# Layer 0's input is loaded twice instead of stored and read back

## The edit

In layer 0 `x` isn't written to `xs`. The tiles are loaded a second time from the input `xT`, at the points where `xs` was read back, and DVE adds the position table to them again ahead of their `out_update`; for that the table is loaded a second time, into `hb`'s last tile, once the projections have been made. What waited in layer 0 for the store of a tile now waits for DVE's last read of it (`xn`, the normalized value). Layer 1 stores and reads back as before.

```diff
         postab = msf[:, 8192:9472].bitcast(F32)
+        postab2 = hb[:, 15, :].bitcast(F32)
...
-            def spill(l, kt, c):
+            def spill(kt, c):
                 t0, W = CH[c]
                 sp.dma_start(out=d_xs[:, kt, t0:t0 + W], in_=x[:, kt, t0:t0 + W]).then_inc(s_sp[kt], 16)
 
-
-            sp.wait_ge(*blk_at(("mod", 0, 7)))
-            sp.wait_ge(*blk_at(("mod", 0, 15)))
-            for kt in (3, 4, 5, 0, 1, 6, 7, 8, 9, 10, 11, 2, 12, 13, 14, 15):
-                sp.wait_ge(DVE.sem, DVE.at("pos", kt))
-                for c in range(3):
-                    spill(0, kt, c)
             for l in range(L):
                 if l > 0:
                     for ft, c in last_order():
                         sp.wait_ge(DVE.sem, DVE.at("x", ("nm", l), ft, c))
-                        spill(l, ft, c)
+                        spill(ft, c)
+                else:
+
+                    sp.wait_ge(PE.sem, PE.at("projected", l))
+                    sp.dma_start(out=postab2, in_=d_pos).then_inc(s_par["pos"], 16)
 
                 for kt in (0, 3, 4, 5, 6, 7, 8, 9, 10, 1, 2, 11, 12, 13, 14, 15):
                     if kt == 0:
@@ -437,8 +435,9 @@
                         sp.wait_ge(PE.sem, PE.at("Y", l, 3, 4))
                     if kt == 1:
                         sp.wait_ge(PE.sem, PE.at("sumC", l, 2, 3))
-                    sp.wait_ge(s_sp[kt], 48 * (l + 1))
-                    sp.dma_start(out=x[:, kt, :], in_=d_xs[:, kt, :]).then_inc(s_x[kt], 16)
+                    if l > 0:
+                        sp.wait_ge(s_sp[kt], 48)
+                    sp.dma_start(out=x[:, kt, :], in_=(d_xs if l > 0 else d_xT)[:, kt, :]).then_inc(s_x[kt], 16)
...
+            def x_gone(l, what):
+
+                if l == 0:
+                    act.wait_ge(DVE.sem, DVE.at("xn", 0, 0, 2, lies[what][1]))
+                else:
+                    for kt in range(lies[what][0], lies[what][1] + 1):
+                        act.wait_ge(s_sp[kt], 48)
+
...
                     if c == 0 and n in (1, 2):
-                        for kt in range(lies["G%d" % (n % 2)][0], lies["G%d" % (n % 2)][1] + 1):
-                            act.wait_ge(s_sp[kt], 48 * (l + 1))
+                        x_gone(l, "G%d" % (n % 2))
...
+            def position(kt, table, loads):
+                xg = x[:, kt, 0:1024].rearrange("p (r c) -> p r c", r=16, c=64)
+                if kt < 8:
+                    tab = table[:, kt * 16:(kt + 1) * 16].unsqueeze(2).to_broadcast([128, 16, 64])
+                else:
+                    tab = table[:, 128 + (kt - 8) * 64:128 + (kt - 7) * 64].unsqueeze(1).to_broadcast([128, 16, 64])
+                v.tensor_tensor(out=xg, in0=xg, in1=tab, op=ALU.add,
+                                )._wait_ge(s_x[kt], 16 * loads).then_inc(DVE.sem, DVE.step("pos" if loads == 1 else "pos2", kt))
+
             v.wait_ge(s_par["pos"], 16)
             for kt in range(16):
-                xg = x[:, kt, 0:1024].rearrange("p (r c) -> p r c", r=16, c=64)
-                if kt < 8:
-                    tab = postab[:, kt * 16:(kt + 1) * 16].unsqueeze(2).to_broadcast([128, 16, 64])
-                else:
-                    tab = postab[:, 128 + (kt - 8) * 64:128 + (kt - 7) * 64].unsqueeze(1).to_broadcast([128, 16, 64])
-                v.tensor_tensor(out=xg, in0=xg, in1=tab, op=ALU.add,
-                                )._wait_ge(s_x[kt], 16).then_inc(DVE.sem, DVE.step("pos", kt))
+                position(kt, postab, 1)
...
-                def spilled(what):
-                    for kt in range(lies[what][0], lies[what][1] + 1):
-                        v.wait_ge(s_sp[kt], 48 * (l + 1))
+                def x_gone(what):
+
+                    if l == 0:
+                        v.wait_ge(DVE.sem, DVE.at("xn", 0, 0, 2, lies[what][1]))
+                    else:
+                        for kt in range(lies[what][0], lies[what][1] + 1):
+                            v.wait_ge(s_sp[kt], 48)
...
                     if c == 0:
                         v.wait_ge(s_x[ft], 16 * (l + 2))
+                        if l == 0:
+                            v.wait_ge(DVE.sem, DVE.at("pos2", ft))
                     v.scalar_tensor_tensor(out=x[:, ft, t0:t0 + W], in0=ps[:, ring.of("out", l, ft, c), 0:W],
                                            scalar=modc(l, 2, ft, CJ[c]), in1=x[:, ft, t0:t0 + W], op0=ALU.mult, op1=ALU.add,
                                            )._wait_ge(PE.sem, PE.at("out", l, ft, c)).then_inc(DVE.sem, DVE.step("x", key, ft, c))
                     ring.emptied("dve", DVE.n, "out", l, ft, c)
+                if l == 0:
+                    v.wait_ge(s_par["pos"], 32)
                 for ft in range(12):
+                    for k in {9: (9, 12), 10: (10, 13), 11: (11, 14, 15)}.get(ft, (ft,)) if l == 0 else ():
+                        position(k, postab2, 2)
                     for c in range(3):
```

More of the change, by code:

```diff
@@ L1099, in tanhs @@
                     if n == 0:
-                        for kt in range(lies["d%d" % d][0], lies["d%d" % d][1] + 1):
-                            act.wait_ge(s_sp[kt], 48 * (l + 1))
+                        x_gone(l, "d%d" % d)
                     else:
@@ L1150, in conv_copy @@
                     if c == 0 and j == 0:
-                        for kt in range(lies["vc"][0], lies["vc"][1] + 1):
-                            act.wait_ge(s_sp[kt], 48 * (l + 1))
+                        x_gone(l, "vc")
                     if c == 0 and j == 3:
@@ L1172, in diag @@
                     else:
-                        for kt in range(lies["dg"][0], lies["dg"][1] + 1):
-                            act.wait_ge(s_sp[kt], 48 * (l + 1))
+                        x_gone(l, "dg")
                     for k in range(1, 31, 2):
@@ L1181, in xb_copy @@
                     if t == 0 and c == 0:
-                        for kt in range(lies["xbT"][0], lies["xbT"][1] + 1):
-                            act.wait_ge(s_sp[kt], 48 * (l + 1))
+                        x_gone(l, "xbT")
                     act.activation(out=xbT[:, t, t0:t0 + W], in_=ps[:, ring.of("xb", l, t, c), 0:W], func=AF.Copy,
@@ L1479, in conv_a @@
                     if n == 1:
-                        spilled("xc1")
+                        x_gone("xc1")
                     o = xc[n % 2].rearrange("p (g s) -> p g s", g=NSEG, s=SEG)
@@ L1544, in diag @@
                     else:
-                        spilled("dg")
+                        x_gone("dg")
                     for k in range(0, 31, 2):
```

## What the kernel has to compute

```python
xs = x_sample + _grid_pos_embed(L, ROWS, x_sample.dtype)[None]
xp = x_prompt
for l in range(DEPTH):
    ...
    xp, h_last = _layer(xp, mod_ctx, h0_ctx, *p)
    xs, _ = _layer(xs, mod_lat, state, *p)
# _layer:
h = _rmsnorm(x, norm_mix) * (1 + scale1) + shift1
u = h @ w_in
...                       # mixer: RG-LRU (A), Fourier (B), convolution (C)
x = x + gate1 * (m @ w_out)
h = _rmsnorm(x, norm_ffn) * (1 + scale2) + shift2
g_, up = jnp.split(h @ w_gu, 2, axis=-1)
x = x + gate2 * ((jax.nn.silu(g_) * up) @ w_down)
```

## Where the time went without the edit

| what | value |
|---|---|
| times of three runs | 3810.44, 3934.53, 4207.99 us (median 3934.53) |
| the profiled execution | 3808.98 us |
| its span on the slowest core | 3807.4 us |
| PE, DVE, ACT busy | 3503.2, 1247.9, 927.1 us |
| software queue (weights) | 300.34 MB, 43.4% of 16 engines' span |
| hardware queue (SP's transfers) | 63.82 MB, 5.1% of 16 engines' span |
| 100 to 150 us: PE busy, DMA share, moved | 10.22 us, 1.02, 166 GB/s |
| 150 to 200 us | 28.58 us, 1.04, 224 GB/s |
| 200 to 250 us | 30.63 us, 0.96, 192 GB/s |
| 250 to 300 us | 42.66 us, 0.61, 108 GB/s |
| 300 to 400 us | 92.17 us, 0.76, 132 GB/s |

### One profiled run, no edit

One profiled execution on the slowest core, in us unless ns is written; L12 is line 12 of the kernel. 1 busy time (PEld: TensorE's weight loads), 2 busy tenths in 40 slices (PEclk: granted clock), 3 DMA queues, 4 the chain that ended last, 5 costly groups with the idle time before them and its releaser, 6 DMA issues.

```text
span 3807.4 us, 54205 instructions; the slowest of 8 cores (3789.9 to 3807.4 us)
## 1 busy us (share of the span) xinstructions
PE 3503.2 (92%) x22852; PEld 1945.3 (51%) x22852; DVE 1247.9 (33%) x1901; ACT 927.1 (24%) x1539; POOL 159.8 (4%) x306
## 2 busy tenths in 40 slices
PE   1379988989999999999998998998999999999997
PEld 1235545545555555555555554554555555555554
DVE  2335555133122121303125665524313121221216
ACT  3335575131000000000015767614000000000003
POOL 0000000000000000000000000000000000000000
PEclk9689999999999999999999999999999999999999
DMA  8986646636554566455564222433433333333333
GB/s 197 182 169 115 123 80 162 123 70 114 108 108 92 111 114 121 77 111 100 100 135 113 42 55 46 126 81 60 89 67 56 67 56 67 56 67 56 67 56 123
DMA packets 72124, 367.63 MB, mean 97 GB/s; under 512 B 8256, under 2 KB 16704, under 8 KB 35536
## 3 DMA queue, kind: packets, MB, share of 16 engines
q0 software_dynamic: 43376, 300.34, 43.4%
q1 hardware_dynamic: 28512, 63.82, 5.1%
HBM read 632.84 MB, written 31.54 MB: 174 GB/s over the span
## 4 chain that ended last, share of the span: by engine, by line
PE 83%; DMA 8%; ACT 3%; DVE 2%; issue 2%; SPq 2%; POOL 0%; DVEq 0%; POOLq 0%; ACTq 0%
PE ps L495 71%; PE ps L867 6%; DMA sb_ms<-ws 4%; DMA sb_wr<-ws 2%; PE ps L514 2%; SPq L411 2%; DMA sb_sc<-ws 2%; PE ps L532 1%; PE ps L582 1%; PE ps L588 1%; DVE sb_ms L1570 1%; DMA sb_x<-xT 1%; PE ps L522 0%; PE ps L823 0%; DVE sb_x L1770 0%
## 5 line engine op out<-in xcount | busy, mean ns | idle before, releaser
L495 PE MATMUL ps<-sb_hb,sb_wr 128*128 128x512 bf16 (+1 forms) x6912 | 1282.0, 347 | 38.9 <-DMA sb_wr<-ws 22.2
L495 PEld LDWEIGHTS ps<-sb_hb,sb_wr 128*128 128x128 bf16 x6912 | 677.4, 99 | 625.3 <-issue 71.3
L1328 ACT ACTIVATE sb_ms<-ps 128x512 f32<-128x512 f32 (+1 forms) x264 | 138.5, 525 | 2002.5 <-PE ps L495 2002.4
L1719 DVE TENSOR_TENSOR sb_ms<-sb_ms,ps 128x512 bf16<-128x512 f32 (+1 forms) x264 | 158.0, 599 | 1374.9 <-PE ps L495 1369.4
L495 PE MATMUL ps<-sb_hb,sb_sc 128*128 128x512 bf16 (+1 forms) x3168 | 580.2, 345 | 5.5 <-DMA sb_sc<-ws 5.5
L1743 DVE SCALAR_TENSOR_TENSOR sb_x<-ps,sb_modv,sb_x 128x512 f32<-128x512 f32 (+1 forms) x576 | 377.7, 661 | 378.2 <-PE ps L495 354.2
L495 PEld LDWEIGHTS ps<-sb_hb,sb_sc 128*128 128x128 bf16 x3168 | 309.1, 98 | 267.8 <-issue 9.1
L495 PE MATMUL ps<-sb_ms,sb_wr 128*128 128x512 bf16 (+1 forms) x2112 | 390.3, 345 | 4.6 <-DMA sb_wr<-ws 3.4
L495 PEld LDWEIGHTS ps<-sb_ms,sb_wr 128*128 128x128 bf16 x2112 | 204.4, 98 | 174.9 <-issue 8.4
L867 PE MATMUL ps<-sb_ms,sb_wr 128*128 128x512 bf16 (+1 forms) x1408 | 270.8, 351 | 18.0 <-DMA sb_wr<-ws 18.0
L1021 ACT ACTIVATE sb_sq<-sb_x 128x512 bf16<-128x512 f32 (+1 forms) x240 | 130.2, 556 | 415.6 <-DVE sb_x L1695 250.4
(11 more groups left out here) (134 smaller groups left out, 2045.8 us busy)
## 6 DMA issues: line engine op xcount, KB each, us to landing
sb_wr<-ws POOLq DMA_DIRECT2D x140, 1024.0 KB, 8.7
sb_ms<-ws POOLq DMA_DIRECT2D x79, 1024.0 KB, 12.5
sb_sc<-ws POOLq DMA_DIRECT2D x57, 1024.0 KB, 8.5
sb_x<-xs SPq DMA_DIRECT2D x32, 640.0 KB, 9.9
xs<-sb_x SPq DMA_DIRECT2D x64, 256.0 KB, 8.9
sb_x<-xT SPq DMA_DIRECT2D x16, 640.0 KB, 46.2
yT<-sb_x SPq DMA_DIRECT2D x32, 256.0 KB, 2.1
xs<-sb_x SPq DMA_DIRECT2D x32, 128.0 KB, 11.0
```

Of the source, the lines that this page charges most:

```text
L495: ins = pe.matmul(out, lt, rh, start=(i == 0), stop=(i == len(mms) - 1))
L1328: act.activation(out=th[:, i % 2, 0:W], in_=ps[:, ring.of("gg", l, t, c), 0:W], func=AF.Silu,)._wait_ge(PE.sem, PE.at("gg", l, t, c)).then ...
L1719: v.tensor_tensor(out=ms[:, tl, t0:t0 + W], in0=th[:, FFN_TURN[(t, c)] % 2, 0:W], in1=ps[:, ring.of("uu", l, t, c), 0:W], op=ALU.mult,)._w ...
```

## Timing with the edit

New time over old: 0.9966, so close to no change.

The kernels before and after ran eight times each. The ratio of the changed kernel's time to the time before is 0.9966, with a 95% interval of 0.9954 to 0.9977: about 13 us less, 3798 us beside 3811. The medians of all eight, 3813.81 us before and 3871.11 after, also hold executions in which the cores of one die ran at a lower clock and took longer; those are left out of every ratio and time that is compared in this document. The profiled execution took 3796.58 us, and the median of its eight cores' spans is 3786.4 us, where before it was 3799.9: 13.5 us less.

A forecast was written before the change was run, and what follows sets the result against it. The prediction took the DMA engines to bind from about 160 to 225 us: 3810, less 27 (taken between the chain's 22 and the bytes' 32), plus 1 for additions, gives 3784 us, range 3767 to 3808.

The forecast's parts named there:

- What bounds the kernel there: From about 160 to 225 us the DMA engines bind, busy nearly all the time (share 1.04 and 0.96).
- strongest rival: Freed DMA time only lets blocks wait in their slots, while all 20 us of additions hold up PE: 3830 us.
- about 11 us fall away: First projection block's load, issued at 137.94 us: 20.8 us from the stores' start, against 9.66 beside no stores.
- the chain's 22 us: Gain by the chain of waits: about 11 us at the first projection block plus 11.3 us at the next three links.
- The 11.3 us of the next three links: The next three loads in the chain of waits, 13.52, 15.08 and 11.63 us, shrink to 9.66: another 11.3 us.
- The bytes as a second estimate: 10.5 MB of stores removed, at 3.0 us a MB on the hardware queue: 32 us of all 16 engines.
- The additions: Output projection: 16 additions of 1.22 us on DVE, about 20 us, should hide in idle time; 1 us counted.
- The rival in which they hold TensorE up for 20 us: The additions' half of the strongest rival: PE held up through late PSUM banks or late tiles; the whole gives 3830 us.
- The gain lasts to the end: After the stretch from about 160 to 225 us PE is the limit, so the gain should last to the end.

## Review

### Why the prediction was half right

The prediction forecast 3784 us, 26 less than 3810. The change brought 13 us (ratio 0.9966, interval 0.9954 to 0.9977), so the direction held and the size was twice too large.

**The main cause of the outcome.** Layer 0's 10.5 MB of stores slowed the few weight loads that TensorE waited for between 160 and 225 us, and without them the mixer's first convolution comes 12.2 us sooner. With 10.5 MB of unrelated stores, on which nothing in the mixer waits, added to the changed kernel, the stretch from the first projection matmul to the first convolution matmul took 138.4 us, against 124.8 in the changed kernel and 137.0 in the kernel before. The Trainium skill ("DMA: Bandwidth & Descriptors", section "Queues, rings and completion order") says that each DMA engine takes turns between the queues that have work, a packet at a time. The runs agree in kind: a load beside stores was slowed, not stopped, and with 21 MB of unrelated stores the weights' queue held 56.1% of the engines' time and the stores' 49.7% from 200 to 210 us, with one load under way. The turns weren't one for one in the profile's packets, of which 116 were weights and 607 stores. Half the engines' time is about what the load times fit: blocks queued with nothing else moving landed 6.3 us apart, so by an estimate half the engines add 6.3 us to the 8.0 to 9.4 us (medians of the cores) that loads not queued behind another took in the changed kernel, which makes 14.3 to 15.7; measured are 13.9 to 15.1 for the same loads beside stores.

**What bounds the kernel there: half right.** The DMA share of 1.04 and 0.96 was read as the DMA engines binding throughout the stretch. But part of that time was stores moving in gaps in which no weight block was on its way: on the slowest core from 181.7 to 192.0 us, and some 3 us more. In the changed kernel the share is 0.08 from 180 to 190 us, 0.47 from 190 to 200, 0.56 and 0.60 after that; over 170 to 230 us and all eight cores it averages 0.57, against 1.02 before. That is 0.45 of 60 us: 27 us of engine time, of the 31 that the stores had cost, now stands empty. From about 179 to 187.6 us no load can start, since the next block's slot still holds one that TensorE is using; behind that, loads go out one at a time and fill the engines about half. The prediction named as its strongest rival that the freed DMA time is of little use, as the chain runs through one slot at a time; that half of the rival is much of what happened. A second 10.5 MB of stores cost more than the first (18.0 us against 13.6), which fits gaps that were already filled. With three slots in place of one for the early modulation blocks the changed kernel gained nothing (124.9 us against 124.8): the gap moved to 190 to 210 us, where the in-order queue of issues waited for a slot of the projection blocks.

**The step that failed: "about 11 us fall away" at the projection block issued at 137.94 us.** This term was half of the chain's 22 us, and about 1 us came of it; it is 10 us of the 13 by which the forecast was too large. Measured: its load took 43.77 us before and 42.25 after, and over the cores TensorE reached it 1.0 us sooner. The prediction took the 20.8 us from the stores' start (160.9 us) to its landing for the time of one load, and set the 9.66 us of a load on an idle queue against it. It called the block the first projection block; it was in fact the second projection block, the last of a run of issues: three weight blocks were still to land after 160.9 us, so 20.8 us is 6.9 us a block, and with the stores gone the same three took 18.8 us, 6.3 each. The DMA engines were full with weights alone: the share in the changed kernel was 1.02 from 160 to 170 us.

**The 11.3 us of the next three links: the sum right, the parts in some luck.** The prediction let the next three loads that TensorE waited for, of 13.52, 15.08 and 11.63 us, shrink to 9.66 each: 3.9, 5.4 and 2.0 us. From the second projection block on, the lead over the kernel before did grow from 1.0 to 12.2 us, by 11.2 us. Most of it came in one link, the load of 15.08 us that became one of 9.09: the lead grew from 4.2 to 10.5 us there, by 6.3. The first load shrank to 8.41 us but TensorE had waited only 0.37 us for it, and the lead grew by 1.8; the third took 11.12 us, and the lead grew by 1.1. Another 1.4 us came from TensorE's clock, which no term had: the 32 matmuls on the second block took 8.75 us where the granted clock was 0.83 from 180 to 190 us, and 7.07 us in the changed kernel, where it was 1.00, after a wait of 1.85 us in place of 4.66.

**The bytes as a second estimate: wrong use.** The stores' 32 us of engine time was measured well (194 to 163 us on the hardware queue), and it was averaged with the chain's 22 us to give 27, which added 5 us to the forecast. Here the removal brought 13 of the 32 us, since TensorE waited for the engines in part of that time only. With the block's term at its measured 1.0 us the chain alone would have given 12 us.

**The additions: right.** 16 additions of 1.22 us went into DVE's idle time, and the update after one still waited 2.69 us for TensorE. The output projection took 171.2 us against 173.2. With the stores put back and the additions kept the kernel took 3813.68 and 3818.58 us, the time of before within the scatter. The rival in which they hold TensorE up for 20 us isn't seen.

**The gain lasts to the end: right.** 12.2 us at the first convolution matmul, 13.5 us between the median spans.

Open: with the stores cut to two columns of each piece the stretch took 129.0 us, 4.2 more than without any. The lag was complete at the first mixer modulation block, 2.5 us of it in the second projection block's load and the rest at TensorE's lower clock. The small stores' own work in the DMA engines is the likely cause, as loads took longer while they lasted (10.9 us against 8.1 for the next one), but no run took it apart.

### What to carry to other kernels

A DMA share of 1 doesn't say that all the traffic in it is on the path: look at when each load was issued and what held the next one back, and ask whether the traffic to be removed ran in time in which the loads had no free slot. Price it by the loads that the chain waits for while it runs, here 5.6 to 7.0 us for each that isn't queued behind another, and don't average that with its engine time, which here came to more than twice the gain. And where a load's time from issue to landing is long, count the blocks queued ahead of it before blaming what else moves; compare it with the same queue, not with a load on an idle one.

### What the runs showed of the hardware

Weight blocks of 1 MB in SBUF landed every 6.3 us when three were queued with nothing else moving, and every 6.9 us with the stores' start beside them. A single one, issued when its slot came free, took 7.8 to 11.1 us in the changed kernel (slowest core), and 14.2 to 15.1 us beside stores on the hardware queue. Three queued together in the run with 21 MB of stores landed 7.5 and 7.4 us apart, against 5.9 and 4.9 in the changed kernel: the stores hurt loads that come one at a time more than loads that are queued.

The GB/s of the windows count the bytes as written. With a DMA share of about 1 they were 164 to 177 while weights alone moved (the kernel before, slices from 110 to 160 us) and 354 while the stores moved almost alone (180 to 190 us). But the weights are read as float32 and land as bfloat16: the page counts 633.17 MB read from HBM for 300.34 MB of weights written, twice which is 600.68, and 31.5 MB of `x` tiles. Counted as read, the weights moved 328 to 354 GB/s, much as the stores did. So the lower figure is no sign of room that was left beside the weights.
